# Loading the down weights of a mixture-of-experts layer through ScalarE's queue

**Profiler page.** The page is one execution under the profiler, slowest core; times in us unless marked ns, Lnnn a source line. Parts: engine busy times, 40 slices in busy tenths (PEclk is TensorE's granted clock), DMA queues, the critical chain, the costliest instruction groups (busy, mean ns, idle before and its releaser), DMA issues. The chain is left out here.

```text
span 1432.8 us, 16937 instructions
## 1 busy us (share of the span) xinstructions
PE 1232.4 (86%) x5606; PEld 630.5 (44%) x5606; DVE 389.5 (27%) x729; ACT 279.1 (19%) x399; POOL 161.4 (11%) x290
## 2 busy tenths in 40 slices
PE   7999999999848888888888888888888888888880
PEld 5888888888723333333333333333333333333320
DVE  5755555564621111111111111111111111111114
ACT  5433223332201111111111111111111111111111
POOL 1000000000011111111111111111111111111101
PEclk9999999999969989889898989989889898989985
DMA  8633233234299999999999999999999999999934
GB/s 276 232 92 99 88 91 99 88 109 185 105 360 403 412 406 415 414 408 409 411 408 416 415 412 420 417 416 418 416 409 415 412 404 412 408 411 414 415 125 176
DMA packets 75858, 459.86 MB, mean 321 GB/s; under 512 B 13248, under 2 KB 13248, under 8 KB 26560
## 3 DMA queue, kind: packets, MB, share of 16 engines
q1 hardware_dynamic: 70560, 451.23, 79.5%
q0 software_dynamic: 5280, 8.40, 1.7%
HBM read 453.63 MB, written 10.81 MB: 324 GB/s over the span
## 5 line engine op out<-in xcount | busy, mean ns | idle before, releaser
L657 PE MATMUL bank<-ring,arena 128*64 128x512 f32 x2048 | 452.8, 595 | 1.0 <-DVE arena L1064 1.0
L681 PE MATMUL y_ps<-ring,arena 128*64 128x512 f32 x1024 | 324.7, 793 | 33.7 <-ACT arena L809 33.7
L657 PEld LDWEIGHTS bank<-ring,arena 128*64 128x64 f32 x2048 | 148.6, 138 | 293.9 <-issue 293.9
L507 PE MATMUL bank<-ring_r 128*128 128x512 f32 x640 | 200.7, 395 | 10.0 <-DVE ring_r L846 10.0
L681 PEld LDWEIGHTS y_ps<-ring,arena 128*64 128x64 f32 x1024 | 91.4, 181 | 220.0 <-issue 207.0
L1069 DVE TENSOR_TENSOR arena<-bank,arena 64x512 f32<-64x512 f32 x64 | 44.4, 693 | 479.3 <-ACT arena L807 479.3
L1074 DVE COPY arena<-y_ps 64x512 f32<-64x512 f32 x64 | 44.4, 693 | 370.6 <-PE y_ps L681 370.6
L507 PEld LDWEIGHTS bank<-ring_r 128*128 128x128 f32 x640 | 120.2, 190 | 34.3 <-issue 10.0
L669 PE MATMUL bank<-ident,arena 64*128 64x64 f32 x256 | 43.1, 296 | 99.1 <-issue 99.1
L507 PE MATMUL bank<-ring_r,arena_r 128*128 128x512 f32 x320 | 125.6, 393 | 0.0
L429 POOL DMA_INDIRECT y_rows<-arena,sca_idx x64 | 56.9, 889 | 465.2 <-issue 443.1
(11 more groups left out here) (147 smaller groups left out, 672.0 us busy)
## 6 DMA issues: line engine op xcount, KB each, us to landing
ring<-in_w_gate SPq DMA_DIRECT2D x128, 1024.0 KB, 16.8
ring<-in_w_up SPq DMA_DIRECT2D x128, 1024.0 KB, 27.3
ring<-in_w_down SPq DMA_DIRECT2D x128, 1024.0 KB, 25.4
arena<-in_w_in SPq DMA_DIRECT2D x56, 512.0 KB, 3.6
ring<-y_rows SPq DMA_DIRECT2D x4, 1024.0 KB, 8.0
arena<-in_w_out SPq DMA_DIRECT2D x7, 512.0 KB, 3.2
ring<-in_xT SPq DMA_DIRECT2D x4, 512.0 KB, 7.6
resid<-in_x SPq DMA_DIRECT2D x1, 2048.0 KB, 7.7
```

The source lines that it names most:

```text
L507: last = pe.matmul(bank[k], w[k][:, c * P:(c + 1) * P], h[:, c, :], start=(c == 0 and w is in_hi and h is h_hi), stop=(c == NC - 1 and w i ...
L657: last = pe.matmul(bank[b][k * CAP:(k + 1) * CAP, :], xs[b][:, c, :], ring[:, 3 * s + k, c * FE:(c + 1) * FE], start=(c == 0), stop=(c == ...
L681: last = pe.matmul(bank[4 + b][h * CAP:(h + 1) * CAP, :], hidT[:, c, :], ring[:, 3 * s + DOWN, c * D + h * HALF:c * D + (h + 1) * HALF], s ...
```

**Old kernel.**

| what | before |
|---|---|
| time, median of 3 runs | 1436.05 us (1433.22 to 1437.84) |
| time of the profiled execution | 1434.49 us |
| span of the profile | 1432.8 us |
| TensorE matmul busy | 1232.4 us (86%) |
| ScalarE busy | 279.1 us (19%) |
| VectorE busy | 389.5 us (27%) |
| DMA over the span | 459.86 MB, mean 321 GB/s |
| mean granted TensorE clock | 0.904 of full speed |

**Reference program.**

```python
h = _rmsnorm(x, g_mix[l]); proj = h @ w_in[l]          # 1024 x 7168
...
x = x + merged @ w_out[l]
h2 = _rmsnorm(x, g_ffn[l]).reshape(-1, D_MODEL)
g_idx = jnp.argmax(h2 @ w_rg, axis=-1)                 # 8 groups
...
top_l, top_i = lax.top_k(e_logits, TOP_K)              # 2 of the 8 experts of the group
...
def expert_block(args):                                # for each of 64 experts
    xe, e = args
    hid = jax.nn.silu(xe @ w_gate[e]) * (xe @ w_up[e]) # w_gate, w_up: 1024 x 512
    return hid @ w_down[e]                             # w_down: 512 x 1024
```

**Change tried.** The loads of the down weights of experts 3 to 63 leave SyncE's program and its queue. ScalarE issues them instead, both halves of an expert's down after it has copied the down result of the expert three earlier. Its loop body becomes six experts, since the ring's slot must be fixed in the body, and the last four experts are written out behind the loop. In the further passes, which these inputs don't need, SyncE loads the down weights of the first three experts.

```diff
-            def load_expert(e, freed, s):
+            def load_expert(e, freed, s, with_down=False):
                 for h in range(2):
                     sp.wait_ge(gu_used[h], freed)
                     load_gate_up(e, s, h)
-                for h in range(2):
-                    sp.wait_ge(dn_used[h], freed)
-                    load_down(e, s, h)
+                if with_down:
+                    for h in range(2):
+                        sp.wait_ge(dn_used[h], freed)
+                        load_down(e, s, h)
...
+            def load_down(e, n, s):
+
+                src = (w_down[bass.ds(e, 1)].rearrange("o (p c) d -> (o p) (c d)", c=NF)
+                       if not isinstance(e, int) else w_down[e].rearrange("(p c) d -> p (c d)", c=NF))
+                for h in range(2):
+                    act.wait_ge(dn_used[h], n + 1)
+                    cs = slice(h * UNIT // 2, (h + 1) * UNIT // 2)
+                    act.dma_start(ring[:, 3 * s + DOWN, cs], src[:, cs]).then_inc(dn_in[s][h], 16)
+
-            def act_block(n, i, b):
+            def act_block(n, i, b, e_load, s):
                 act.wait_ge(gu_used[1], n + 1)
                 act.wait_ge(hid_ready, n + 2)
                 act.activation(g_act, bank[b][0:CAP, :], ACT.Silu).then_inc(g_act_ready, 1)
...
                 act.activation(ye[b][:, 0:HALF], bank[4 + b][0:CAP, :], ACT.Copy).then_inc(ye_ready[0], 1)
+                if not isinstance(e_load, int) or e_load < NE:
+                    load_down(e_load, n, s)
...
-                with act.Fori(0, NE // 2) as i:
-                    for b in range(2):
-                        act_block(n0 + 2 * i + b, i0 + i, b)
+                with act.Fori(0, NE // (2 * SLOTS)) as i:
+                    for k in range(2 * SLOTS):
+                        act_block(n0 + 2 * SLOTS * i + k, i0 + SLOTS * i + k // 2, k % 2,
+                                  2 * SLOTS * i + k + SLOTS, k % SLOTS)
+                for n in range(NE - NE % (2 * SLOTS), NE):
+                    act_block(n0 + n, i0 + n // 2, n % 2, n + SLOTS, n % SLOTS)
```

More of the change, by code:

```diff
@@ L351, in _ @@
                     for s in range(SLOTS):
-                        load_expert(s, n0, s)
+                        load_expert(s, n0, s, with_down=True)
                     with sp.Fori(1, NE // SLOTS) as i:
```

**Predicted.** The prediction took the weight queue and TensorE's chain, side by side at nearly the same rate, as the bound. Of 27 us from saved table loads it counted two thirds: 1436 - 18 = 1418 us, range 1400 to 1445 us.

**After the run.** The kernel needs nearly the same time, 0.32% more.

| | before | after |
|---|---|---|
| time, median | 1433.87 us (1432.79 to 1437.96, 18 runs) | 1439.03 us (1437.29 to 1442.78, 18 runs) |
| span of the profile | 1432.8 us | 1439.1 us |
| mean granted TensorE clock | 0.904 | 0.931 |
| table loads in the expert loop | 32 | 10 |

The ratio of after to before is 1.0032, 95% interval [1.0024, 1.0039]: slower by 0.3%. The forecast was 18 us faster.

The account below looks back on a forecast made before the run.

Parts of the forecast that it names:

- The saved table loads: ScalarE's SiLU ahead of the hidden transposes: about 11 loads remain of 32, removing 21 x 1.28 = 27 us from TensorE's chain.
- Two thirds of the saved time as gain: Whole expert loop: the weight queue is already 99% busy, so only 18 of the 27 us were counted as gain.
- The queue move as neutral: Down loads on ScalarE: issued up to 2 or 3 us later, landing in 25.7 us against some 47, so no wait.
- The ways to a loss: Expert loop: two ways for each expert to grow by 0.5 us, giving about 1450 us; chance of slower 0.18.
- ScalarE held in its DMA issues beyond its room: ScalarE's loop: down issues exceed its 6.3 us of room, each expert growing by 0.5 us; about 1450 us, slower 0.18.
- two queues that interleave worse: Weight loads on two DMA queues: worse interleaving, each expert growing by 0.5 us; about 1450 us, slower 0.18.

**Why the prediction was wrong.**

The main cause: the arrival of the weights is the floor, and only a few us of compute could be saved above it. The kernel before already kept its DMA engines busy at 412 GB/s, and no kernel here that loads all its weights went beyond 413 GB/s from 500 to 1300 us. All that the change takes off TensorE's chain beyond a few us turns into waits for weights, and the separate queue for down makes gate and up come later, which costs 9.5 us. The two parts, measured apart: the longer ScalarE loop alone took 1429.55 us, about 6 us less than the kernel before measured beside it (1435.63 us), and the queue move on top of it brought 1439.03 us.

Two terms of the forecast's sum failed. It put 18 us of gain on the saved table loads where 6 us came, and it put nothing on the queue move, which cost 9.5 us: together the 21 us between 1418 and 1439 us. The second one turned a gain into a loss. That 1439 us still lies inside 1400 to 1445 us is luck.

- **The saved table loads.** ScalarE loads a function table before the SiLU in the first expert of each round of its loop. The forecast took the load for one per loop body, which the change lengthens from two experts to six, and put 27 us on TensorE's chain. The loads fell from 32 to 10 and the gap ahead of the hidden transposes from 99.1 to 71.0 us, 28 us. The mechanism was right and its size too small: with 14.6% fewer weight bytes per expert, where bandwidth is not the limit, the longer loop took the time from 1434.77 to 1360.17 us. Of these 74.6 us, 28.2 us are the gaps and 46.4 us are down matmuls, whose busy time fell from 324.7 to 278.3 us. Down of an expert takes 3.65 us at 2.4 GHz all through, and 5.2 to 6.3 us where part of it is granted 1.2 GHz; that happened in 46 of 63 downs read with the old loop, in 25 of 63 with the new. The Trainium skill's page "ScalarE: Activation LUTs", section "What ACT_TABLE_LOAD costs", has 1283 ns for the load itself, and each load here took 1283 ns.

- **Two thirds of the saved time as gain.** This is the first step that failed. The forecast saw a queue at 99.1% of its engines' time and 404 GB/s, and still took 18 of 27 us as gain, without working out the share; what it had read was that TensorE's idle gaps did not end on weights. No wait means only that the lead is not yet gone. In the kernel before the margin of the first half of gate and up (the time from its last completion to TensorE's first use) shrank from 26.7 us at expert 6 to 5.6 us at expert 60, so about 5 us were to be had by a faster TensorE, whatever its chain saves. The longer loop alone confirms it: 6 us faster, a margin of 0.0 to 4.0 us from expert 18 on, 49.7 us of waits for up, and the last weights landed at 1385.0 us of the span, against 1385.3 us before.

- **The queue move as neutral.** This is the second step that failed. The forecast asked whether down would be in time, found 25.7 us to land against some 47 us to use, and stopped. Down was in time indeed: it landed in 9.4 us, and lay unused for about 30 us. The bytes that it overtook paid: up took 39.7 us instead of 27.6 (both medians from 500 to 1300 us). With the longer loop alone, up of expert 62, the last but one, landed at 1365.0 us of the span, in the kernel after at 1377.2 us, with the 4 MiB of down of 62 and 63 now ahead of it. Those are 4.19 MB / 412 GB/s = 10.2 us, and the rest of the 12.2 us is about the 2.2 us by which the very last landing is later (1387.2 against 1385.0 us). From there TensorE had its own chain of 25 us to the end, at 1402.1 us instead of 1391.7. The page "DMA: Bandwidth & Descriptors" of the Trainium skill, section "Queues, rings and completion order", states that each DMA engine goes round between the queues it has work for, packet by packet; the 9.4 us of the short queue beside the 39.7 us of the long one fit that.

- **Half of that cost is shown, half is accounted for less well.** With down of the last three experts issued through SyncE again, behind their gate and up, the kernel took 1434.64 us, 4.4 us less than the change. That leaves 5.1 us, which no run took apart. By an estimate from the rates, one part is the DMA without work between 430 and 450 us, where ScalarE issued down at 432.19 us, after the down matmuls, while SyncE with the longer loop alone issued it at 428.50 us, during them: 346 against 404 GB/s, 1.2 MB, some 2.8 us. That is 3.7 us later, where the forecast had 2 or 3. The rest would be lateness that TensorE had built up before expert 61; its cause stays open.

- **The ways to a loss.** The forecast named two: ScalarE held in its DMA issues beyond its room, and two queues that interleave worse, each expert growing by 0.5 us. ScalarE was not held in its issues: two took 0.85 to 0.90 us in the stretch from 900 to 960 us, against 6.3 us of room. Two queues did not move fewer bytes in the steady stretch either, 413 GB/s with both from 600 to 1300 us. So neither was the one that came. Their sum was uneven too: 64 x 0.5 = 32 us less the 27 us of saved loads is 1441 us, and 1450 us only with the 18 us that the forecast counted; 1450 us lies outside its own range. The Trainium skill's page "DMA: Bandwidth & Descriptors", section "Rules for kernel authors", says that spreading loads over several engines doesn't raise bandwidth; the measured rates agree.

- **Did the kernel after live off the saved table loads?** Hardly. With a small Exp that brings the 32 table loads back before the SiLU, it took 1445.53 us, 6.5 us more, and its waits for up fell from 58.2 to 16.1 us.

**What to carry to other kernels.**

Where a DMA queue is busy all the time, read how far the landings are ahead of their use at the start and at the end of the loop: here it shrank from 27 to 6 us, and a shorter compute chain was worth that last lead and no more. Take the lead by the last completion of a load. Moving a part of the loads to another queue changed their order here, not their rate: what had its own short queue overtook the rest, so ask which bytes are then late, and what of the compute stands behind the last of them. And a loop body that holds one table load pays for it once per round, 32 times with two experts in the body and 10 times with six; with the first six experts written out ahead of the loop, in the run that issued down one expert later, a single load was left. Before judging a change of queue, look whether it also changed the loop.

**What the runs showed of the hardware.**

The sixteen completions of one load drift apart while the queue is never empty. For the first half of down, one load of 1 MiB, the time from the first to the last of them grew in the kernel before from 2.6 us at expert 6 to 11.6 at 24 and 19.9 at 48; with the lighter loads and the old loop it was 0.7 to 1.7 us at the same experts, and on ScalarE's own queue in the kernel after 0.4 to 0.9 us. For the first half of gate and up, two loads, it grew in the kernel before from 5.8 to 14.9 and 23.0 us, and in the kernel after to 30.4 us.

A load has landed only with its last part, so the latest part sets the lead. In the kernel before the first completion of gate and up still came 28.2 us ahead of its use at expert 60 (32.5 at expert 6), while the last one fell from 26.7 to 5.6 us. With the longer loop alone the mean of its 32 completions gained on TensorE, from 4.7 us ahead at expert 18 to 15.7 at 60, while TensorE kept waiting for the last one. So the floor that TensorE met is that of the latest parts, and 412 GB/s is what all sixteen engines moved meanwhile. It shows in the DMA view of the kernel before from 1360 to 1385 us, where the rate tapers over 19 us instead of breaking off (the sixteen completions of the last load spread from 1366.3 to 1385.3 us):

```profile
GB/s 419 419 419 419 419 406 406 419 446 328 288 249 223 210 184 223 197 216 151 157 157 131 131 131 131 131 118 105 105 105 105 79 52 39 26 26 26 26 26 13
```

Whether it is the same DMA engine that lags each time, and why, stays open. The other surprise is the clock. With lighter loads, the old loop has a gap of 2.2 us instead of 0.9 us ahead of the hidden transposes in every second expert, the new one in every sixth. The down matmuls of the old loop took 46.4 us longer, more than the 28.2 us of the gaps themselves. With the old loop and lighter loads the granted clock from 500 to 1300 us was 0.89, with the new loop 0.94:

```profile
500.00:1300.00 800.00, 692.70 (x3129) 253.82 (x3126) 108.01 (x156) 114.55 (x182) 113.96 (x209) 0.89 0.93 358
```

```profile
500.00:1300.00 800.00, 708.80 (x3390) 266.14 (x3387) 116.32 (x168) 99.20 (x178) 122.34 (x224) 0.94 0.96 380
```
